# A two-block model on one core: convolution sums and attention share the upper PSUM banks, and two more column pairs use the seven-product scheme

## The diff under test

Slots 36 and 37 become seven-product slots in both layers. The attention uses PSUM banks 4 and 5 alone: rounds of four heads where a query tile has 16 or 144 keys, of two heads where it has 272 (8 rounds in layer 0 and 6 in layer 1, before 6 and 4); a round starts every second slot, its transposes come at the start of the next slot and its value product within that one. Six of the eight convolution tiles are summed in banks 6 and 7, three at a time, with one drain for three taps. The layer norm starts at slot 35 in both layers; the attention's token differences are made at 35 and 36, each with a count of its own.

```diff
-SCORES = (17, 20, 23, 26, 29, 32)
-CONV_SUM_J, ATT_SUM_J = (36, 37), (35, 33)
-MIXED = [*range(2, 8), 9, 11, 12, 15, 18, 21, 24, 27, 35, *range(OA_J, OC_J + 3), *range(WO_J + 1, MIXES)]
+SCORES = range(17, 33, 2)
+CONV_SUM_J, ATT_SUM_J = 35, 36
+MIXED = [*range(2, 8), 9, 11, 12, 15, 18, 21, 24, 27, 35, 36, 37, *range(OA_J, OC_J + 3), *range(WO_J + 1, MIXES)]
 CONV_STEPS = [{8: 3, ..., 25: 1, 26: 1, **late}
-              for late in ({27: 4, 28: 8, 29: 3, 30: 7, 31: 5, 32: 3, 33: 4, 34: 4, 35: 1},
+              for late in ({27: 4, 28: 8, 29: 3, 30: 7, 31: 5, 32: 3, 33: 4, 34: 5},
                            {27: 5, 28: 5, 29: 6, 30: 8, 31: 6, 32: 4, 33: 3, 34: 2})]
...
 def rounds(l):
-    return [(t, g) for t in range(3) for g in range(2) if t or l < LAYERS - 1]
+    return [(t, slice(h, h + n)) for t in range(3) if t or l < LAYERS - 1
+            for n in (4 if t < 2 else 2,) for h in range(0, 8, n)]
+def head_columns(n, rows):
+    return PS[0:rows, 4:6, :].rearrange("p b c -> p (b c)").rearrange("p (i c) -> p i c", i=n)
...
 # TensorE, before(j) and within(j)
                 if j in SCORES[:len(R)]:
                     scores(SCORES.index(j))
+                if j - 1 in SCORES[:len(R)]:
+                    turn_weights(SCORES.index(j - 1))
...
                 if j - 1 in SCORES[:len(R)]:
-                    turn_weights(SCORES.index(j - 1))
-                if j - 2 in SCORES[:len(R)]:
-                    attend(SCORES.index(j - 2))
+                    attend(SCORES.index(j - 1))
...
 # ScalarE: exponents(j) now ahead of copy_g(j) or keep_plain(j, 0), keep_turned(j - 1) ahead of copy_a(j)
+                    if j in SCORES[:len(R)]:
+                        exponents(SCORES.index(j))
...
 # VectorE
+            taps_in = PS[:, 6:8, :].rearrange("p b c -> p (b c)")
             def conv_tap(tiles, j):
-                for c in tiles:
+                for i, c in enumerate(tiles):
+                    to = CVG[:, c, NQ]
+                    kept = to if len(tiles) == 2 else taps_in[:, (T2 - Q0) * i:(T2 - Q0) * (i + 1)]
+                    if j == 30:
+                        kept, of = to, kept
+                    else:
+                        of = kept
...
-                        stt(CVG[:, c, NQ], CVA[:, c, j + Q0:j + T2], dw_w[l][:, c, j:j + 1], CVG[:, c, NQ],
+                        stt(kept, CVA[:, c, j + Q0:j + T2], dw_w[l][:, c, j:j + 1], of,
                             ALU.mult, ALU.add)
...
-                    elif n % 2:
-                        conv_tap((2, 3, 4), (n - 31) // 2)
                     else:
-                        conv_tap((5, 6, 7), (n - 31) // 2)
+                        conv_tap((2, 3, 4) if n < 62 else (5, 6, 7), n % 31)
                         dr()
...
-                if j - 1 in SCORES[:len(R)]:
-                    weigh(SCORES.index(j - 1))
...
-                if j in CONV_STEPS[l]:
-                    conv_work(done, done + CONV_STEPS[l][j])
+                steps = CONV_STEPS[l].get(j, 0)
+                if j in SCORES[:len(R)]:
+                    conv_work(done, done + (steps + 1) // 2)
+                    weigh(SCORES.index(j))
+                    conv_work(done + (steps + 1) // 2, done + steps)
+                else:
+                    conv_work(done, done + steps)
```

More of the change, by code:

```diff
@@ L475, in build @@
             made=5, kept=5, gained=2 * KD, gate_scaled=2, sq=2 * KD, added=2, sums=2, root=2, normed=2 * KD, wi_made=1, wi_kept=1, v_turned=3, v_kept=3, iroped=2, logits=4,
-            relu=4, relu_used=4, qk_sq=2, qk_sums=3, qk_read=3, qk_root=1, qk_normed=1, swapped=3, swap_used=3, scores=6, max=6, exp=6,
-            prob=6, pt_made=6, pt_kept=6, o_made=6, o_kept=6, gate_made=2,
+            relu=4, relu_used=4, qk_sq=2, qk_sums=3, qk_read=3, qk_root=1, qk_normed=1, swapped=3, swap_used=3, scores=8, max=8, exp=8,
+            prob=8, pt_made=8, pt_kept=8, o_made=8, o_kept=8, gate_made=2,
             gate_kept=2, up_made=2, up_kept=2, down_used=8, fold_made=12, h_added=KD, quad_part=3 * QUADS,
@@ L482, in build @@
             glu=4, gts=3, lam_act=2, lam_dve=2, i_swaps=2, rnn_dve=4, rnn_act=4, conv_in=2, conv_sums=2, conv_dve=2, conv_act=3,
-            pool_halves=1, dve_halves=11)
+            pool_halves=1, dve_halves=14)
         IN_ORDER = dict(
@@ L491, in build @@
             pool_halves=dict(in_others=1),
-            dve_halves=dict(in_halves=1, att_halves=1, conv_halves=4, mix_halves=5))
+            dve_halves=dict(in_halves=1, att_halves=4, conv_halves=4, mix_halves=5))
         L = dict(zip(LAYER_COUNTS, zeroed))
@@ L870, in scores @@
             def scores(r):
-                t, g = R[r]
+                t, hs = R[r]
                 first, rows = QT[t]
+                n = hs.stop - hs.start
                 if r:
@@ L878, in scores @@
                     pe.wait_ge(L["swap_used"], B["swap_used"] + 3)
-                for j in range(4):
-                    last = mm(PS[0:rows, 4 + j, 0:KEYS[t]], Qb[:, 4 * g + j, first:first + rows], Kb[:, g, 0:KEYS[t]],
+                for i in range(n):
+                    h = hs.start + i
+                    last = mm(head_columns(n, rows)[:, i, 0:KEYS[t]], Qb[:, h, first:first + rows], Kb[:, h // 4, 0:KEYS[t]],
                               start=True, stop=True)
@@ L884, in turn_weights @@
             def turn_weights(r):
-                t, g = R[r]
+                t, hs = R[r]
                 _, rows = QT[t]
+                heads_n = hs.stop - hs.start
                 pe.wait_ge(L["prob"], B["prob"] + r + 1)
-                for j in range(4):
+                for i in range(heads_n):
                     for s, (at, n) in enumerate(key_tiles(t)):
-                        last = nc.tensor.transpose(PS[0:n, 4 + j, P * s:P * s + rows], SB[0:rows, j, at:at + n],
-                                                   ident[0:rows, 0:rows])
+                        last = nc.tensor.transpose(head_columns(heads_n, n)[:, i, P * s:P * s + rows],
+                                                   SB[0:rows, i, at:at + n], ident[0:rows, 0:rows])
                 last.then_inc(L["pt_made"], 1)
             def attend(r):
-                t, g = R[r]
+                t, hs = R[r]
                 _, rows = QT[t]
+                g, heads_n = hs.start // 4, hs.stop - hs.start
                 pe.wait_ge(L["pt_kept"], B["pt_kept"] + r + 1)
@@ L901, in attend @@
                 for s, (_, n) in enumerate(tiles):
-                    last = mm(PS[:, 4, 0:4 * rows], Vb[0:n, s, P * g:P * g + P], PT[0:n, s, :, 0:rows],
+                    last = mm(PS[:, 4, 0:heads_n * rows], Vb[0:n, s, P * g:P * g + P], PT[0:n, s, 0:heads_n, 0:rows],
                               start=s == 0, stop=s == len(tiles) - 1)
@@ L935, in within @@
                 if j - 1 in SCORES[:len(R)]:
-                    turn_weights(SCORES.index(j - 1))
-                if j - 2 in SCORES[:len(R)]:
-                    attend(SCORES.index(j - 2))
-                if j == CONV_SUM_J[l]:
+                    attend(SCORES.index(j - 1))
+                if j == CONV_SUM_J:
                     pe.wait_ge(L["o_kept"], B["o_kept"] + len(R))
@@ L942, in within @@
                     sum_parts(CSUM[:, 0], 4, NQ, L["conv_sum"])
-                if j == CONV_SUM_J[l] + 2:
+                if j == CONV_SUM_J + 2:
                     pe.wait_ge(L["conv_sq_in"], B["conv_sq_in"] + 1)
@@ L966, in tensor_layers @@
                         pe.wait_ge(L["in_others"], B["in_others"] + 1)
+                    if j == OA_J:
+                        pe.wait_ge(L["att_halves"], B["att_halves"] + 3)
                     if j == OC_J:
@@ L969, in tensor_layers @@
                     product_c(j)
+                    if j == OA_J + 1:
+                        pe.wait_ge(L["att_halves"], B["att_halves"] + 4)
                     if j == OC_J + 1:
@@ L1227, in exponents @@
             def exponents(r):
-                t, _ = R[r]
+                t, hs = R[r]
                 rows, nk = QT[t][1], KEYS[t]
                 act.wait_ge(L["max"], B["max"] + r + 1)
-                for j in range(4):
+                for j in range(hs.stop - hs.start):
                     last = a(SB[0:rows, j, 0:nk], SB[0:rows, j, 0:nk], ACT.Exp, bias=NM[0:rows, j:j + 1],
@@ L1237, in keep_turned @@
             def keep_turned(r):
-                t, _ = R[r]
+                t, hs = R[r]
                 rows = QT[t][1]
+                heads_n = hs.stop - hs.start
                 act.wait_ge(L["pt_made"], B["pt_made"] + r + 1)
[L1242 to L1248, removed]
+                for s, (_, n) in enumerate(key_tiles(t)):
+                    last = a(PT[0:n, s, 0:heads_n, 0:rows], head_columns(heads_n, n)[:, :, P * s:P * s + rows], ACT.Copy)
                 last.then_inc(L["pt_kept"], 1)
             def keep_heads(r):
-                t, g = R[r]
+                t, hs = R[r]
                 first, rows = QT[t]
+                n = hs.stop - hs.start
```

(89 more changed lines are left out.)

## What the kernel has to compute

```python
for l in range(DEPTH_2):                       # 2 layers
    n = rms_norm_2(h, mix_norm_g[l])
    q, k, v, qi, ki, wi, xr, yg, cv, gt = _split_cols(n @ w_in[l])
    # 8 query heads, 2 key heads of 128; each query keeps its best 64 keys
    attn = dsa_attention(rotary(norm(q)), rotary(norm(k)), v, rotary(qi), rotary(ki), wi * idx_scale)
    rnn = rg_lru_branch(xr, yg, ...)
    cnv = conformer_conv_branch(cv, ...)       # GLU, 31 causal taps per channel, layer norm, swish
    g_attn, g_rnn, g_conv = jnp.split(sigmoid(gt), 3, axis=-1)
    merged = g_attn * (attn @ w_o_attn[l]) + g_rnn * (rnn @ w_o_rnn[l]) + g_conv * (cnv @ w_o_conv[l])
    h = h + merged @ w_out[l]
    h = h + ffn(rms_norm_2(h, ffn_norm_g[l]))
```

## Baseline

| | |
|---|---|
| time, median of 3 runs | 1718.28 us (1715.67 to 1719.57) |
| the profiled execution's own time | 1715.31 us |
| its span in the trace | 1713.5 us |
| PE busy | 1662.7 us (97% of the span) |
| DVE busy | 1136.8 us (66%) |
| ACT busy | 556.5 us (32%) |
| POOL busy | 660.5 us (39%) |
| chain that ended last, by engine | PE 86%, DVE 7%, ACT 2% |
| convolution taps on DVE (L1474), 480 instructions | 236.3 us, mean 550 ns |
| plain products (L785), 1600 records | 374.1 us |
| seven-product slots (L742), 2800 records | 365.1 us (209.6 + 155.5) |

### Its profile

The page is one execution under the profiler, slowest core; times in us unless marked ns, Lnnn a source line. Parts: engine busy times, 40 slices in busy tenths (PEclk is TensorE's granted clock), DMA queues, the critical chain, the costliest instruction groups (busy, mean ns, idle before and its releaser), DMA issues.

```text
span 1713.5 us, 36091 instructions
## 1 busy us (share of the span) xinstructions
PE 1662.7 (97%) x14758; PEld 1475.4 (86%) x14758; DVE 1136.8 (66%) x2047; ACT 556.5 (32%) x1255; POOL 660.5 (39%) x581
## 2 busy tenths in 40 slices
PE   5999998999999999999999999999999999999999
PEld 3777657999889988878889999989888889999999
DVE  5647155665378889995757664368888977576743
ACT  3233463444343444424130100233554314220100
POOL 1534103553045342114636554165122027446552
PEclk9999996999999999999999999999999999999999
DMA  9333200000544434333435444543343343444543
GB/s 383 117 113 123 74 1 2 4 4 4 199 147 136 160 124 148 124 122 124 151 121 197 152 163 160 166 148 126 125 171 124 135 150 131 160 164 170 173 160 111
DMA packets 53379, 225.71 MB, mean 132 GB/s; under 512 B 5088, under 2 KB 29024, under 8 KB 29280
## 3 DMA queue, kind: packets, MB, share of 16 engines
q1 hardware_dynamic: 53216, 223.40, 37.4%
HBM read 222.34 MB, written 1.05 MB: 130 GB/s over the span
## 4 chain that ended last, share of the span: by engine, by line
PE 86%; DVE 7%; ACT 2%; DVEq 2%; DMA 1%; issue 1%; ACTq 0%; SPq 0%
PE PS L742 17%; PE PS L785 17%; PE PS L1052 15%; PE PS L1076 8%; PE PS L2552 5%; PE PS L2664 3%; DVE arena L1474 2%; PE PS L2073 2%; PE PS L2086 2%; PE PS L724 1%; PE PS L2761 1%; PE PS L902 1%; PE PS L865 1%; PE PS L1016 1%; DMA ring<-stream_dram 1%
## 5 line engine op out<-in xcount | busy, mean ns | idle before, releaser
L785 PE MATMUL PS<-arena,ring 128*128 128x272 f32 (+1 forms) x1600 | 374.1, 388 | 0.9 <-DVE arena L1698 0.5
L785 PEld LDWEIGHTS PS<-arena,ring 128*128 128x128 f32 x1600 | 298.8, 190 | 57.9 <-issue 7.0
L1918 POOL TENSOR_TENSOR arena<-ring 128x512 f32<-128x512 f32 x50 | 72.5, 1449 | 447.2 <-DMA ring<-stream_dram 397.1
L1474 DVE SCALAR_TENSOR_TENSOR arena<-arena,par 128x272 f32<-128x272 f32 (+1 forms) x480 | 236.3, 550 | 7.3 <-issue 0.4
L742 PE MATMUL PS<-arena,ring 128*128 128x136 f32 (+1 forms) x1600 | 209.6, 279 | 2.3 <-ACT arena L1162 2.0
L742 PEld LDWEIGHTS PS<-arena,ring 128*128 128x128 f32 x1600 | 199.6, 190 | 9.6 <-ACT arena L1162 2.8
L742 PE MATMUL PS<-arena 128*128 128x136 f32 (+1 forms) x1200 | 155.5, 281 | 4.4 <-DVE arena L1579 3.9
L1052 PE MATMUL PS<-arena 128*128 128x136 f32 (+1 forms) x1280 | 152.1, 277 | 0.0
L742 PEld LDWEIGHTS PS<-arena 128*128 128x128 f32 x1200 | 146.8, 192 | 6.0 <-DVE arena L1735 2.6
L1052 PEld LDWEIGHTS PS<-arena 128*128 128x128 f32 x1280 | 148.7, 191 | 0.0
L1052 PE MATMUL PS<-arena,ring 128*128 128x136 f32 (+1 forms) x960 | 116.1, 277 | 0.0
(11 more groups left out here) (416 smaller groups left out, 2950.5 us busy)
## 6 DMA issues: line engine op xcount, KB each, us to landing
ring<-stream_dram SPq DMA_DIRECT2D x185, 1024.0 KB, 4.9
ring<-stream_dram SPq DMA_DIRECT2D x32, 512.0 KB, 4.3
ring<-stream_dram SPq DMA_DIRECT2D x16, 384.0 KB, 3.5
arena<-x_dram SPq DMA_DIRECT2D x1, 2048.0 KB, 8.3
cst<-const_dram SPq DMA_DIRECT2D x1, 1080.0 KB, 6.7
out_dram<-H SPq DMA_DIRECT2D x4, 256.0 KB, 3.8
cst<-const_dram SPq DMA_DIRECT2D x1, 912.0 KB, 12.2
arena<-stream_dram SPq DMA_DIRECT2D x1, 512.0 KB, 11.1
```

What stands on the lines that cost most here:

```text
L785: last = mm(PS[:, 2 * (j % 2) + f, nw], w[:, k, P * f:P * f + P], src[:, k, nw], start=k == 0, stop=k == KD - 1)
L1474: stt(CVG[:, c, NQ], CVA[:, c, j + Q0:j + T2], dw_w[l][:, c, j:j + 1], CVG[:, c, NQ], ALU.mult, ALU.add)
L1918: g.tensor_tensor(to[:, 0], w21, w22, ALU.add).then_inc(L["summed"], 1)
```

## Measured

Change in run time: +0.60%.

The changed kernel takes 1726.61 us (median of 9 runs, 1721.38 to 1730.41) where the kernel before takes 1717.61 us (median of 9, 1713.57 to 1719.57): 1.0060 times as long, 95% interval 1.0047 to 1.0074. The profiled execution took 1726.91 us, its span is 1725.1 us.

The account below looks back on a forecast made before the run. TensorE, busy 97% of the span, was taken to bound the mixing slots. Terms -2.4 - 2.1 + 3.5 + 2 gave +1 us, no measurable change: 1719 us, between 1712 and 1727.

Parts of the forecast that it names:

- slot 25 alone is tight: Attention rounds: slot 25 is tightest for a softmax within one slot; transposes wait about 1.5 us in layer 0, 2 in layer 1.
- The prediction's own way to a slower end: Attention rounds: VectorE lags in most of 14, TensorE waits about 1 us in each, giving about 1730 us; slower's chance 0.30.
- The transposes' wait: Attention rounds: TensorE's transposes wait for the weighted softmax, 2.1 us in all before the change; this should mostly go.
- Exponents ahead of the copies: Slots 21 and 27: exponents first on ScalarE hold back a product by 0.5 us each, 2 us over both layers.
- The rounds' own TensorE time: Attention rounds: the forecast's sum has no term for added TensorE work from more rounds.
- The two seven-product slots: Slots 36 and 37: seven products save about 0.82 us each in layer 0; over both layers 2.4 us.
- Taps in PSUM: Convolution taps summed in PSUM shorten or lengthen VectorE's work off the path; no time in the sum.

## Review

### Why the prediction was wrong

**The main cause.** The kernel is 9.0 us slower (1726.61 against 1717.61 us, ratio 1.0060, interval 1.0047 to 1.0074) because of the attention's part of the change: its rounds are more in number, and each has to go through its softmax within one slot of TensorE. With that part alone, and taps, slots and norm as before, the kernel took 1726.81 against 1716.52 us, 1.0065 (1.0044 to 1.0085). In its trace the stretch between slots 17 and 35 lost 3.71 and 5.71 us in the two layers, the one between 35 and 45 nothing. In the first the transposes waited 4.3 us for VectorE's weighing and the seven products of slots 21 and 27 waited 3.6 us for a copy behind the exponents, where the kernel before waits 2.1 us in all for the weighing; TensorE was also busy 3.5 us longer. No run has the one-slot deadline without the extra rounds, so this split is read from the traces alone. The forecast, 1 us slower and no measurable change, missed the slowdown; the measured time lies at the upper end of the stated range of 1712 to 1727 us.

**The step that failed: that slot 25 alone is tight.** The prediction looked for the longest VectorE work in one slot and priced that slot at 1.5 us of waiting in layer 0 and 2 us in layer 1. In the changed kernel that round does not wait at all in layer 0, and 0.85 us in layer 1. In layer 0 its product and half of its scans took 2.54 and 2.57 us, in place of 3.01 and 3.48 before, since GpSimd had all but ended its weight sums when they began. The longest wait, 2.06 us, came in layer 0 behind slot 19, whose round has only 16 keys. VectorE was still in the taps of slot 18 and began the bias 5.5 us after the scores were ready. What makes a round late is how far VectorE lags when it arrives, and the sum had taken it to be on time everywhere else. The prediction's own way to a slower end, VectorE lagging in most of the 14 rounds and TensorE waiting about 1 us in each, came nearer: six of them waited, 0.21 to 2.06 us.

**The transposes' wait, 2.1 us, that should mostly go.** It rose to 5.0 us in six places.

**Exponents ahead of the copies, priced at 2 us.** The mechanism was right and the size too small: 3.6 us in four waits of 0.24 to 1.21 us. Two other orders did not give it back. With the exponents behind those copies this wait went, the transposes' wait grew from 5.0 to 9.9 us, and the kernel took 1730.59 against 1716.52 us (1.0079). With the weighing ahead of all taps the transposes' wait fell to 0.9 us, the wait for the copy grew to 7.1 us, and it took 1732.24 against 1715.65 us (1.0096). In both, the order only chose who was late.

**The rounds' own TensorE time, put at nothing.** The attention's two-head rounds and the restarts around them cost some 3 us in the changed kernel, waits and clock aside: between slots 17 and 35 TensorE was busy 4.8 us longer over both layers, of which an estimated 1.7 us are a lowered clock.

**The two seven-product slots, priced at -2.4 us.** The stretch from slot 35 to 45 gained 0.66 us. The earlier norm brings a sigmoid and the first half of a swish together on ScalarE at slot 38, and TensorE waits 2.43 and 2.32 us for a copy behind them. With the sigmoid two slots later that stretch gained another 4.47 us, most of it because the clock no longer fell there (granted clock 1.00 in place of 0.98 and 0.97), and the kernel took 1722.06 against 1715.65 us, 1.0040 (1.0028 to 1.0052). The gain of the slots is there, and a new wait took it.

**Taps in PSUM, held to lie off the path.** They are on it: with all taps in SBUF the changed kernel took 1732.01 against 1716.52 us, 1.0093 (1.0064 to 1.0122). They are what the early norm and the two slots need. With those alone, and taps in SBUF, twelve taps beside GpSimd's weight sums took 12.11 us, against 5.30 us in PSUM, a gate behind them came late, TensorE waited 3.50 us for it, and the kernel took 1722.95 against 1716.52 us, 1.0034 (1.0013 to 1.0056). The attention's part alone costs 10.3 us and norm and slots alone 6.4 us, 16.7 together; with both and the taps in SBUF 15.5 us were measured, and with the taps in PSUM 9.0. That the PSUM taps take back the loss of norm and slots, and not some of the attention's, is read from the wait that they remove; no run has norm, slots and PSUM taps without the attention's part, which frees the banks.

**Not priced at all: the clock after a wait.** Behind the waits of 2.06 and 2.43 us in layer 0, 16 records each ran at or near half rate (granted clock 0.71 and 0.56 over the stretch), which cost some 1.7 us each, nearly as much as the wait. In layer 1 both kernels have one such stretch between slots 35 and 45, the kernel before behind a wait of 2.45 us. So in the two profiled executions the clock makes an estimated 3.4 us of the 9.7 us lost between slots 17 and 45. It is not the main cause: with the attention's part alone the granted clock between these slots was that of the kernel before, and the kernel was 10.3 us slower.

### What to carry to other kernels

A shorter schedule for a chain across engines has to be checked against how far each in-order engine lags when the chain reaches it, not against the chain's own length: in the profiled execution the round with the least work waited longest. In the two orders tried here, moving an item ahead or back only named another item that was late. Splitting a chain into more rounds also costs the bounding engine time of its own. The gain by fewer products showed only once the copies that serve them no longer queued behind table loads on ScalarE.

### What the runs showed of the hardware

A VectorE operation with its accumulator in PSUM was not slowed by GpSimd: 12 taps of 256 columns took 5.30 us beside GpSimd's additions (0.44 us each), as 18 such taps just before, nearly all without them, took 7.99 us (0.44 us each). The same 12 taps with both tensors in SBUF took 12.11 us (1.01 us each). The Trainium skill's page "VectorE: DVE Perf Modes", section "Two Vector instructions with no wait between them", says that an operation with two SBUF tensor inputs reads the second through an interface that GpSimd shares; the measured pair agrees with that.

The granted clock of TensorE fell to its lower level, 1.2 of 2.4 GHz, behind waits of 2.06 and 2.43 us in layer 0: eight records of 136 columns took 1.94 us in place of 1.09. In layer 1 it fell behind two waits in a row, of 2.32 and 1.00 us, and the eight records between them were still fast (1.13 us). It did not fall behind the single waits of 0.21 to 1.21 us in slots 17 to 35 of the same kernel, nor behind one of 1.55 us in the kernel before.

ScalarE's change of function cost 1.28 us of table load each time, and the next activation began right behind it (load from 809.71, activation at 811.00). The Trainium skill's page "ScalarE: Activation LUTs", section "What ACT_TABLE_LOAD costs", gives about 1283 ns, which agrees, and about 1380 ns of drain on top, which these rows don't show.
